# Window attention: key scores as three rounded products over 64 rows, with split queries and keys

**Profile.** How to read it: one execution, slowest core, us unless ns; L and a number is a source line. 1 busy time by engine, 2 the same in 40 slices (tenths; PEclk the granted TensorE clock), 3 DMA queues, 4 the chain that set the end, 5 groups by cost and what they waited for, 6 DMA issues and landing times. The chain is left out here.

```text
span 3726.6 us, 38258 instructions
## 1 busy us (share of the span) xinstructions
PE 3131.1 (84%) x13922; PEld 1534.4 (41%) x13922; DVE 1167.0 (31%) x1757; ACT 785.3 (21%) x1353; POOL 693.7 (19%) x536
## 2 busy tenths in 40 slices
PE   3697999979749999995378799999979569999990
PEld 0586666644423333331044444444434323333330
DVE  0322444423340000002721455666633420000007
ACT  0312222211101111111122344444431101111112
POOL 0011000012200000001400255555552100000004
PEclk8698999989869999997689899999999779999995
DMA  8322232252168999885821000000014189999945
GB/s 329 119 76 50 81 106 85 81 203 96 68 270 310 380 380 416 347 315 198 336 94 24 6 13 12 12 15 12 11 47 163 62 341 374 376 386 369 379 174 197
DMA packets 180553, 681.39 MB, mean 183 GB/s; under 512 B 40944, under 2 KB 67824, under 8 KB 157648
## 3 DMA queue, kind: packets, MB, share of 16 engines
q1 hardware_dynamic: 148432, 597.22, 41.6%
q10 hardware_dynamic: 18848, 44.15, 3.2%
q0 software_dynamic: 13104, 37.76, 2.8%
HBM read 588.00 MB, written 106.27 MB: 186 GB/s over the span
## 5 line engine op out<-in xcount | busy, mean ns | idle before, releaser
L2114 PE MATMUL moe_ps_g<-moe_wgu,moe_xT 128*64 128x512 f32 x2240 | 508.1, 595 | 0.0
L1260 POOL TENSOR_TENSOR mla_acc<-mla_acc,mla_probs 128x512 f32<-128x512 f32 x256 | 345.0, 1362 | 116.7 <-ACT mla_probs L1450 116.5
L2114 PE MATMUL moe_ps_g<-first_wgu,moe_xT 128*64 128x512 f32 x1216 | 280.3, 604 | 2.2 <-ACT moe_xT L2192 2.2
L2248 DVE COPY moe_aT<-moe_ps_a 128x256 f32<-128x256 f32 x108 | 45.9, 425 | 741.9 <-PE moe_ps_a L2124 741.9
L2114 PEld LDWEIGHTS moe_ps_g<-moe_wgu,moe_xT 128*64 128x64 f32 x2240 | 154.8, 137 | 290.3 <-issue 290.1
L1450 ACT ACTIVATE mla_probs<-mla_ps_b 128x512 f32<-128x512 f32 x320 | 190.9, 597 | 343.9 <-PE mla_ps_b L1345 335.0
L2137 PE MATMUL moe_ps_y<-moe_wd,moe_aT 128*64 128x512 f32 x1120 | 254.4, 596 | 0.5 <-DVE moe_aT L2248 0.5
L2078 POOL DMA_INDIRECT moe_rows<-scratch_h,ff_tokens x55 | 54.7, 994 | 1069.4 <-PE moe_ps_x L2101 1044.8
L1509 DVE TENSOR_REDUCE mla_top<-mla_ps_a 128x1 f32<-128x1280 f32 x128 | 190.4, 1488 | 97.9 <-PE mla_ps_a L1319 97.4
L2198 ACT ACTIVATE moe_silu<-moe_ps_g 128x256 f32<-128x256 f32 x108 | 41.5, 384 | 735.8 <-PE moe_ps_g L2114 735.8
L783 PE MATMUL wat_ps_b<-wat_q,wat_k 128*128 128x512 f32 x336 | 178.7, 625 | 5.3 <-DVE wat_q L890 5.2
(11 more groups left out here) (281 smaller groups left out, 4391.7 us busy)
## 6 DMA issues: line engine op xcount, KB each, us to landing
moe_wgu<-in_moe_w_gate SPq DMA_DIRECT2D x45, 2048.0 KB, 11.2
moe_wgu<-in_moe_w_up SPq DMA_DIRECT2D x45, 2048.0 KB, 16.1
moe_wd<-in_moe_w_down SPq DMA_DIRECT2D x45, 2048.0 KB, 11.3
first_wgu<-in_moe_w_gate SPq DMA_DIRECT2D x19, 2048.0 KB, 13.1
first_wgu<-in_moe_w_up SPq DMA_DIRECT2D x19, 2048.0 KB, 18.1
first_wd<-in_moe_w_down SPq DMA_DIRECT2D x19, 2048.0 KB, 14.2
scratch_y<-moe_y ACTq DMA_DIRECT2D x216, 128.0 KB, 7.7
mods_w<-in_ada_w SPq DMA_DIRECT2D x12, 2048.0 KB, 27.3
```

What stands on the lines that cost most here:

```text
L1260: nc.gpsimd.tensor_tensor(sum_at[:, :], sum_at[:, :], probs[:, here, j, :], ALU.add).then_inc(added[j], 1)
L2114: last = nc.tensor.matmul(ps_g[n % 2][s * UNIT:(s + 1) * UNIT, :], xT[m % 2][:, k, at:at + UNIT], wgu[b][:, :, k, s * HALF:(s + 1) * HALF] ...
```

**Old kernel.**

| what | us |
|---|---|
| median of 3 runs | 3727.43 (3726.35 to 3729.32) |
| the profiled execution, own time | 3728.49 |
| its span | 3726.6 |
| TensorE busy over the span | 3131.1 (84%) |
| stretch 365 to 560 of the window attention: TensorE busy | 188.71 of 195.00 |
| the same stretch: VectorE, ScalarE, GpSimd busy | 87.10, 51.84, 13.71 |
| its granted clock | 0.99 of full |

**Task.**

```python
def softmax_with_sink(s, sink):
    m = jnp.maximum(jnp.max(s, -1, keepdims=True), sink)
    p = jnp.exp(s - m)
    return p / (jnp.sum(p, -1, keepdims=True) + jnp.exp(sink - m))

# 16 query heads, 4 key heads (4 queries to a key), head size 64, 1024 tokens + 256 context tokens
def attend_block(blk):            # 128 queries
    s_win = jnp.einsum('bqhgd,bkhd->bhgqk', qb, kb).astype(jnp.float32) * scale   # 3 tiles of 128 keys
    s_win = jnp.where(valid, s_win, -jnp.inf)
    s_ctx = jnp.einsum('bqhgd,bkhd->bhgqk', qb, kc).astype(jnp.float32) * scale   # 256 keys
    p = softmax_with_sink(jnp.concatenate([s_win, s_ctx], -1), sink_b).astype(v.dtype)
    ...
```

**Patch.** The zero-filled rows go, and products run over the 64 rows of data, or over 65 where the row of maxima takes part. Queries and keys are each split into a rounded part and the rounded rest. A chunk becomes three rounded products: rounded keys (65 rows, with ones) by rounded queries (with the row of maxima), rounded keys by rest of the queries, rest of the keys by rounded queries. VectorE makes the rests; the row of maxima goes into the rounded query tile of the step, which is so held until the chunks of its step are done; the maxima are taken in a rounded tile.

```diff
-        q_round = [st.sb(f"q_round{b}", [P, A_GROUP, P], F32R) for b in range(2)]
-        k_round = [st.sb(f"k_round{b}", [P, TALL], F32R) for b in range(2)]
+        q_lo = [st.sb(f"q_lo{b}", [A_HD, A_GROUP, P], F32R) for b in range(2)]
+        q_row = [st.sb(f"q_row{b}", [VW, A_GROUP, P], F32R) for b in range(2)]
+        k_hi = [st.sb(f"k_hi{b}", [VW, TALL], F32R) for b in range(2)]
+        k_lo = [st.sb(f"k_lo{b}", [A_HD, TALL], F32R) for b in range(2)]
...
+        top = st.sb("top", [P, A_GROUP], F32R)
...
             def _(pool):
...
+                                pool.wait_ge(key_scored, i * CHUNKS + AHEAD + (before[s - 1] if s else -len(keys_of(STEPS - 1))))
+                                st.settle(pool)
+                                nc.gpsimd.tensor_copy(q_row[s % 2][0:A_HD, :, :], q[b][0:A_HD, :, blk * P:(blk + 1) * P]).then_inc(q_rounded, 1)
...
             def _(pe):
...
-                        qb, a = q_round[s % 2][:, h, :], ps_a[h % 2]
+                        qb, kb, a = q_row[s % 2][0:A_HD, h, :], k_hi[b][0:A_HD, :], ps_a[h % 2]
                         if tiles:
-                            nc.tensor.matmul(a[:, at:BANK], qb, k_round[b][:, tiles[0] * P:(tiles[-1] + 1) * P], start=True, stop=False)
+                            nc.tensor.matmul(a[:, at:BANK], qb, kb[:, tiles[0] * P:(tiles[-1] + 1) * P], start=True, stop=False)
...
-                        nc.tensor.matmul(a[:, BANK:BANK + CTX], qb, k_round[b][:, SEQ:TALL], start=True, stop=True).then_inc(scored, 1)
+                        nc.tensor.matmul(a[:, BANK:BANK + CTX], qb, kb[:, SEQ:TALL], start=True, stop=True).then_inc(scored, 1)
...
-                        last = nc.tensor.matmul(ps_b[n % 2][:, :], k[b][:, t * P:(t + 1) * P], q[b][:, :, blk * P:(blk + 1) * P],
-                                                start=True, stop=mask is None)
+                        at = slice(t * P, (t + 1) * P)
+                        nc.tensor.matmul(ps_b[n % 2][:, :], k_hi[b][:, at], q_row[s % 2][:, :, :], start=True, stop=False)
+                        nc.tensor.matmul(ps_b[n % 2][:, :], k_hi[b][0:A_HD, at], q_lo[s % 2][:, :, :], start=False, stop=False)
+                        last = nc.tensor.matmul(ps_b[n % 2][:, :], k_lo[b][:, at], q_row[s % 2][0:A_HD, :, :],
+                                                start=False, stop=mask is None)
...
             def _(act):
...
-                act.wait_ge(zeros_full, 1)
-                for b in range(2):
-                    for h in range(A_GROUP):
-                        nc.scalar.activation(q[b][A_HD:P, h, :], zeros[A_HD:P, :], ACT.Copy).then_inc(q_zeroed, 1)
...
             def _(dve):
...
-                        nc.vector.tensor_scalar(q[b][A_HD:VW, :, blk * P:(blk + 1) * P], ps_m[0:1, :].rearrange("p (h q) -> p h q", h=A_GROUP),
+                        nc.vector.tensor_scalar(q_row[s % 2][A_HD:VW, :, :], ps_m[0:1, :].rearrange("p (h q) -> p h q", h=A_GROUP),
                                                 -1.0, None, ALU.mult).then_inc(row_ready, 1)
...
+                    def rest_k(b):
+                        dve.wait_ge(k_rounded, 2 * i + b + 1)
+                        nc.vector.tensor_tensor(k_lo[b][0:A_HD, :], k[b][0:A_HD, :], k_hi[b][0:A_HD, :], ALU.subtract).then_inc(k_split, 1)
+
+                    def rest_q(s):
+                        b, blk = PAIR[s]
+                        dve.wait_ge(q_rounded, i * STEPS + s + 1)
+                        nc.vector.tensor_tensor(q_lo[s % 2][:, :, :], q[b][0:A_HD, :, blk * P:(blk + 1) * P],
+                                                q_row[s % 2][0:A_HD, :, :], ALU.subtract).then_inc(q_split, 1)
+
+                    rest_k(0)
+                    rest_q(0)
                     maxima(0)
                     for s in range(STEPS):
                         if s + 1 < STEPS:
+                            if s + 1 == STEPS // 2:
+                                rest_k(1)
+                            rest_q(s + 1)
                             maxima(s + 1)
```

More of the change, by code:

```diff
@@ L645, in stage_window_attention @@
     FILL = (dr["y"].shape[0] // P - FILL_AT + 1) // TURNS
-    FIRST = 2
+    FIRST, AHEAD = 2, 3
     with Stage(nc, "wat") as st:
@@ L657, in stage_window_attention @@
         outs = [st.sb(f"outs{b}", [P, A_GROUP, A_HD]) for b in range(2)]
-        raw, top, denom, inv = (st.sb(n, [P, A_GROUP]) for n in ("raw", "top", "denom", "inv"))
+        raw, denom, inv = (st.sb(n, [P, A_GROUP]) for n in ("raw", "denom", "inv"))
+        top = st.sb("top", [P, A_GROUP], F32R)
         diff, sink_exp = ([st.sb(f"{n}{b}", [P, A_GROUP]) for b in range(4)] for n in ("diff", "sink_exp"))
@@ L664, in stage_window_attention @@
         filled = st.sem("filled")
-        sinks_in, sink_ready, zeros_full, k_zeroed, q_zeroed, zeros_ready, ones_ready, const_ready, q_rounded, k_rounded, scored, max_ready, top_ready, diff_ready = (
-            st.sem(n) for n in ("sinks_in", "sink_ready", "zeros_full", "k_zeroed", "q_zeroed", "zeros_ready", "ones_ready", "const_ready", "q_rounded", "k_rounded", "scored", "max_ready", "top_ready", "diff_ready"))
+        sinks_in, sink_ready, zeros_full, ones_ready, const_ready, q_rounded, q_split, k_rounded, k_split, scored, max_ready, top_ready, diff_ready = (
+            st.sem(n) for n in ("sinks_in", "sink_ready", "zeros_full", "ones_ready", "const_ready", "q_rounded", "q_split", "k_rounded", "k_split", "scored", "max_ready", "top_ready", "diff_ready"))
         row_full, row_ready, key_scored, exp_done, sink_exp_done, pv_full, inv_step, out_done = (
@@ L715, in _ @@
             def _(pool):
-                pool.wait_ge(k_zeroed, 2)
                 for b in range(2):
-                    nc.gpsimd.memset(k[b][A_HD:VW, :], 1.0).then_inc(ones_ready, 1)
+                    nc.gpsimd.memset(k_hi[b][A_HD:VW, :].bitcast(F32), 1.0).then_inc(ones_ready, 1)
                     pool.wait_ge(ones_ready, b + 1)
@@ L724, in _ @@
                         st.settle(pool)
-                        nc.gpsimd.tensor_copy(k_round[b][0:A_HD, :], k[b][0:A_HD, :]).then_inc(k_rounded, 1)
+                        if b == 1:
+                            pool.wait_ge(key_scored, i * CHUNKS + AHEAD)
+                            st.settle(pool)
+                        nc.gpsimd.tensor_copy(k_hi[b][0:A_HD, :], k[b][0:A_HD, :]).then_inc(k_rounded, 1)
                         for s, (b_s, blk) in enumerate(PAIR):
@@ L731, in _ @@
                                 st.settle(pool)
-                                nc.gpsimd.tensor_copy(q_round[s % 2][0:A_HD, :, :], q[b][0:A_HD, :, blk * P:(blk + 1) * P]).then_inc(q_rounded, 1)
+                                pool.wait_ge(key_scored, i * CHUNKS + AHEAD + (before[s - 1] if s else -len(keys_of(STEPS - 1))))
+                                st.settle(pool)
+                                nc.gpsimd.tensor_copy(q_row[s % 2][0:A_HD, :, :], q[b][0:A_HD, :, blk * P:(blk + 1) * P]).then_inc(q_rounded, 1)
             @block.tensor
@@ L737, in _ @@
                 pe.sem_inc(pv_full, 2)
+                pe.sem_inc(key_scored, AHEAD)
                 pe.wait_ge(ones_ready, 2)
-                pe.wait_ge(zeros_ready, 4)
-                pe.wait_ge(q_zeroed, 2 * A_GROUP)
                 pe.wait_ge(const_ready, 2)
@@ L768, in rows @@
                         for h in range(A_GROUP):
-                            last = nc.tensor.transpose(ps_m[0:1, h * P:(h + 1) * P], top[:, h:h + 1], ident)
+                            last = nc.tensor.transpose(ps_m[0:1, h * P:(h + 1) * P], top[:, h:h + 1].bitcast(F32), ident)
                         last.then_inc(row_full, 1)
@@ L777, in chunk @@
                         if c == 0:
-                            if blk in (0, FIRST):
-                                pe.wait_ge((q_first_in if blk == 0 else q_in)[b], 16 * i + 16)
+                            pe.wait_ge(q_split, i * STEPS + s + 1)
                             pe.wait_ge(row_ready, i * STEPS + s + 2)
+                            pe.wait_ge(k_split, 2 * i + b + 1)
                         pe.wait_ge(exp_done, i * CHUNKS + n + 1)
                         mask = {blk - 1: 1, blk + 1: 0}.get(t) if t < NT_X and blk < NT_X else None
-                        last = nc.tensor.matmul(ps_b[n % 2][:, :], k[b][:, t * P:(t + 1) * P], q[b][:, :, blk * P:(blk + 1) * P],
-                                                start=True, stop=mask is None)
+                        at = slice(t * P, (t + 1) * P)
[3 more added lines that the diff above has]
+                                                start=False, stop=mask is None)
                         if mask is not None:
@@ L854, in _ @@
                             n = before[s] + c
-                            act.wait_ge(key_scored, i * CHUNKS + n + 1)
+                            act.wait_ge(key_scored, i * CHUNKS + n + 1 + AHEAD)
                             nc.scalar.activation(probs[s % 2][:, c, :], ps_b[n % 2][:, :], ACT.Exp, scale=A_SCALE).then_inc(exp_done, 1)
```

(5 more changed lines are left out.)

**After the run.** New time over old: 1.1127, so slower.

The kernel after takes 4146.64 us (median of 4 runs, 4145.3 to 4147.15), the kernel before 3726.89 us in the same comparison: ratio 1.1127, 95% interval 1.1114 to 1.1141, 420 us more.

The account below looks back on a forecast made before the run. The prediction took TensorE time to bound the stage: 3727 us before, less 26 for cheaper chunks and 7 for dropped padding, plus 95 for changes of rows, gave 3789 us, range 3738 to 3840.

Parts of the forecast that it names:

- TensorE sets the pace of the stage: Window attention, about 336 to 775 us: TensorE's products hardly wait; VectorE, ScalarE and GpSimd are busy less than half.
- Three rounded products in place of two fp32 passes save 0.16 us a chunk, about 26 us: Chunks of key scores: 0.71 us each in place of 0.86; 168 chunks give about 26 us back.
- The stage starts about 7 us earlier without the zero fills: Stage start: TensorE waited 16.53 us for zero padding; loads and casts keep over half, about 7 us come back.
- The new subtractions fit into VectorE's idle time: In the stage, 40 short and 4 long subtractions on VectorE fit into its idle time.
- Changes between 64-row and taller products cost 0.13 us each, about 730 of them, 95 us: TensorE, in the stage: loads no longer hide when 64-row products alternate with 65 or 128 rows; 95 us added.
- The sum, 3727 - 26 - 7 + 95: Whole kernel: time before, less cheaper chunks and dropped padding, plus changes of rows, gives 3789 us.
- The strongest way to the other side: In the stage, 64 rows cost nothing to enter or leave, only gains stay: 3694 us; chance of faster 0.17.

**Why the prediction was right in direction and wrong in size.**

The main cause of the measured outcome: the products of queries and keys ran over 64 and 65 of the array's 128 rows, and with them TensorE's granted clock stood at 0.50 (1.2 GHz) through the whole stage, 843 us. The kernel before comes to the stage at 0.50 too, but is at 1.00 about 14 us after its first product. With the same three rounded products over 65 rows the kernel took 4009.59 us at a clock of 0.50; with zeros filled in up to row 127, and nothing else changed, 3712.01 us at 0.98. That difference, 298 us, is the larger part of the 420. The changes between 64 and more rows are the smaller part: 4146.64 us as written, 4009.59 us with 65 rows everywhere, 137 us. (The run with 65 rows everywhere also began the stage 10.3 us later, for its zeroing; so the changes cost about 147 us, and 719 of them at 0.21 us give 151.) What was good in the change gives back 16 us: 3712.01 against 3727.62 us of before in that comparison. 298 + 137 - 16 = 419 us. The split holds in this order: part of the 137 us is again the clock, for at full clock a change cost 0.15 us.

How the prediction's steps fared:

- TensorE sets the pace of the stage. Right: after the change it is busy 119.15 of 120 us, and every difference is found in its step: 11.53 us before, 10.72 with full rows, 20.21 with 65 rows, 24.85 after.
- Three rounded products in place of two fp32 passes save 0.16 us a chunk, about 26 us. Right where the clock is full: with the three products over 128 rows a step is 0.81 us shorter, for five chunks. In the kernel after nothing of it is left: at 0.50 a product of 512 columns takes 0.43 us, and three take 1.29 us, against 0.86 us before.
- The stage starts about 7 us earlier without the zero fills. 5.5 us were measured: its first product starts at 344.75 in place of 350.27 us.
- The new subtractions fit into VectorE's idle time. Nearly: TensorE is busy 830.71 of the stage's 843.05 us in the kernel after. At full clock, with 128 rows, TensorE waits 4.4 us in all for VectorE's raw maxima, against 0.3 before; that the subtractions are the reason is not shown.
- Changes between 64-row and taller products cost 0.13 us each, about 730 of them, 95 us. The mechanism was right, and the size near, though it was read from products over 64 columns and only assumed for rows: 0.15 us each at full clock, by scores over 64 rows against scores over 65 rows in the kernel before (3824.13 us in one run, and 3728.25 us); 0.21 us at half clock; the count is 719. A change costs because the next weight load does not hide behind the product before it: in the kernel after it begins 0.70 us after that product's start, where between two 64-row products it begins with it. The Trainium skill, TensorEngine Tiling (Array Packing), Key Properties, says that changing the tiling mode drains TensorE; these loads agree. 65 rows beside 128 cost nothing of the kind: with scores over 65 rows a step takes 11.55 us, before 11.53.
- The sum, 3727 - 26 - 7 + 95. This is the step that failed. Every term was a duration or a distance read at full clock, and the sum took for granted that the stage runs at it; the change of the clock was put at nothing without a reason. No term and no rival stood for it. Even with the changes at their measured 0.15 us the sum would have been about 3800 us; what lacked is that all of TensorE's work in the stage, the untouched value products included, went at about half speed. Ten of those products took 1.23 us before and 2.23 to 2.40 us after.

The strongest way to the other side, that 64 rows cost nothing to enter or leave, was refuted by the scores alone: over 64 rows 3824.13 us, over 65 rows 3728.25 us.

What could have warned: the kernel before filled rows 65 to 127 with zeros at a cost of 9.37 us of ScalarE, in front of products that needed 65 rows, and the latent attention, unfilled at 96 and 97 rows, holds a granted clock of 1.00 (from 2160 to 2280 us). Neither shows a product under 96 rows beside its clock, so the trace of before could not give the size; it could have given a second, much slower case. It also shows that the stage begins at the lower clock (0.54 in its first 14 us), so that the new mix of products had to bring the clock up.

Some of the good part is missing with all products over 128 rows. Its steps save 168 times 0.16 us, about 27 us. From first product to last the stage takes 395.48 us against 417.03, 21.6 us less; TensorE sits idle 19.7 us of it against 15.4 before. Its fills and the clearing of row 64 let it start 3.8 us later than before (354.02 against 350.27), so it ends 17.8 us earlier, and the kernel gained 16.

**What to carry to other kernels.**

A product that leaves rows of the array empty was not cheaper here, and it made everything around it dearer: where the data fill 64 rows and such products make up much of TensorE's stream, try the operands filled with zeros, once, to 96 rows (one run here) or 128. When a sum is made of durations, say at which clock each was read, at which clock the stage begins, and whether the new mix of products will bring it up and hold it; give a low clock a term or at least a rival. And avoid alternating between 64 rows and more: one zero row more (65 in place of 64) took away 96 us here, against a single run with 64.

**What the hardware showed that was not expected.**

- The clock rises with rows of zeros: 0.50 with 65 rows, 0.97 with 96, 0.98 with 128, in the same 120 us stretch and with the same instructions. The added rows hold nothing but zeros, and still the clock comes up with them. The Trainium skill, TensorE: Matmul & The Clock Gate, What's actually happening, says that the gate follows how busy TensorE has been of late. Read by the profile's busy time, 118.30 of 120 us at 65 rows, that would have given full clock; here the measurement decides, and busy time in the profile is not enough to foretell the clock. All these runs begin the stage at 0.50; whether products over 65 rows would also pull down a clock that is up, no run shows.
- It is a matter of the mix: scores alone over 65 rows, among chunks and value products over 128, left the clock at 1.00; scores and chunks over 65 rows, among the same value products, held it at 0.50 from the start of the stage to its end.
- Scores over 64 rows also cost some clock: it was up 45 us after the first product, where with scores over 65 rows it took 11 us, and it was low again for 20 us in the middle of the stage (0.57), where with 65 rows it stayed at 1.00. Whether the changes of shape or the 64-row products themselves do this, the runs do not separate.
